# Logarithms of two heads of the stick-breaking branch in one step, with the branch weights and VectorE's order around them moved

**Trace summary.** One profiled execution on the slowest core, in us unless ns is written; L12 is line 12 of the kernel. 1 busy time (PEld: TensorE's weight loads), 2 busy tenths in 40 slices (PEclk: granted clock), 3 DMA queues, 4 the chain that ended last, 5 costly groups with the idle time before them and its releaser, 6 DMA issues.

```text
span 701.5 us, 9825 instructions
## 1 busy us (share of the span) xinstructions
PE 675.5 (96%) x4003; PEld 391.1 (56%) x4003; DVE 248.4 (35%) x534; ACT 190.9 (27%) x295; POOL 3.6 (1%) x8
## 2 busy tenths in 40 slices
PE   8999999999999999999999999899999999998995
PEld 6999777767777854444444344344344343453433
DVE  5753667667687662112112112121121120210113
ACT  5443576588554511011011011010110110100112
POOL 0010000000000000000000000000000000000000
PEclk9999999999999999999999999999999999999999
DMA  8898741283669999999999999999999999999993
GB/s 317 291 283 251 255 143 59 98 305 116 180 229 384 411 339 384 422 403 429 427 426 426 427 425 426 425 427 424 429 426 426 426 426 428 427 426 420 419 394 121
DMA packets 47527, 243.71 MB, mean 347 GB/s; under 512 B 10433, under 2 KB 13689, under 8 KB 34041
## 3 DMA queue, kind: packets, MB, share of 16 engines
q1 hardware_dynamic: 46888, 241.19, 86.7%
q0 software_dynamic: 448, 1.59, 0.6%
q10 hardware_dynamic: 144, 0.26, 0.1%
HBM read 241.96 MB, written 1.07 MB: 346 GB/s over the span
## 4 chain that ended last, share of the span: by engine, by line
PE 77%; DMA 12%; DVE 5%; issue 2%; ACT 2%; SPq 0%; DVEq 0%; ACTq 0%
PE bank L1849 28%; DMA unit<-in_w 12%; PE bank L1913 11%; PE bank L1486 7%; PE bank L1487 7%; PE bank L1488 7%; PE bank L1828 5%; PE bank L1927 2%; PE bank L1928 2%; DVE low L353 2%; PE bank L1860 1%; PE bank L1887 1%; DMA gmix<-in_g_mix 1%; PE bank L1738 1%; PE bank L1526 1%
## 5 line engine op out<-in xcount | busy, mean ns | idle before, releaser
L1849 PE MATMUL bank<-unit,xT 128*64 128x512 f32 x1008 | 229.9, 602 | 11.1 <-DMA unit<-in_w 6.9
L1849 PEld LDWEIGHTS bank<-unit,xT 128*64 128x64 f32 x1008 | 75.9, 138 | 149.0 <-issue 146.4
L1913 PE MATMUL bank<-unit,hidT 128*64 128x512 f32 x480 | 106.3, 595 | 0.4 <-DMA unit<-in_w 0.4
L1486 PE MATMUL bank<-high,hT_hi 128*128 128x512 f32 (+2 forms) x208 | 79.8, 384 | 1.8 <-DVE low L353 1.5
L1487 PE MATMUL bank<-low,hT_hi 128*128 128x512 f32 (+2 forms) x208 | 77.3, 372 | 0.0
L353 DVE TENSOR_TENSOR low<-unit,high 128x2048 fp32r<-128x2048 f32 (+1 forms) x34 | 70.8, 2099 | 18.1 <-ACT high L348 18.1
L1913 PEld LDWEIGHTS bank<-unit,hidT 128*64 128x64 f32 x480 | 33.6, 137 | 61.5 <-issue 60.0
L1488 PE MATMUL bank<-high,hT_lo 128*128 128x512 f32 (+2 forms) x176 | 65.1, 370 | 0.0
L348 ACT ACTIVATE high<-unit 128x2048 fp32r<-128x2048 f32 (+1 forms) x34 | 59.1, 1757 | 20.0 <-DMA unit<-in_w_in 10.3
L1355 DVE TENSOR_TENSOR y_lo<-bank,y_hi 128x512 fp32r<-128x512 f32 x30 | 20.8, 692 | 94.5 <-ACT y_hi L870 94.5
L851 ACT ACTIVATE sg<-bank,slot_rs 128x512 f32<-128x512 f32 x16 | 11.0, 687 | 150.7 <-DVE slot_rs L1318 150.7
(11 more groups left out here) (262 smaller groups left out, 668.4 us busy)
## 6 DMA issues: line engine op xcount, KB each, us to landing
unit<-in_w SPq DMA_DIRECT2D x78, 2048.0 KB, 27.1
unit<-in_w SPq DMA_DIRECT2D x26, 1024.0 KB, 10.8
unit<-in_w_gate SPq DMA_DIRECT2D x8, 2048.0 KB, 10.6
unit<-in_w SPq DMA_DIRECT2D x10, 512.0 KB, 18.8
unit<-in_w_in SPq DMA_DIRECT2D x2, 2048.0 KB, 15.7
unit<-in_w_o SPq DMA_DIRECT2D x2, 2048.0 KB, 11.4
unit<-in_w_in SPq DMA_DIRECT2D x6, 512.0 KB, 7.6
unit<-in_w_in SPq DMA_DIRECT2D x3, 1024.0 KB, 10.9
```

Source lines behind the costliest of these rows:

```text
L1486: mm(dst, a_hi, b_hi, start=first, stop=False)
L1849: last = mm(bank[4 + w][g * CAP:(g + 1) * CAP, :], xT[:, k, g * CAP:(g + 1) * CAP], up_rows(slots[2 * w + g], k), start=(k == 0), stop=(k ...
L1913: last = mm(bank[6 + n][g * CAP:(g + 1) * CAP, :], hidT[:, c, g * CAP:(g + 1) * CAP], rhs[:, c, n * BANK:(n + 1) * BANK], start=(c == 0), ...
```

**Timings so far.**

| what | us |
|---|---|
| time, median of 3 runs (lowest to highest) | 702.65 (701.99 to 703.77) |
| the profiled execution: its own time; its span | 703.28; 701.5 |
| TensorE busy over the span | 675.5 (96%) |
| VectorE; ScalarE busy over the span | 248.4; 190.9 |
| TensorE busy in 150 to 160; 160 to 170; 170 to 180; 180 to 190 | 8.94; 9.09; 10.00; 9.42 |
| DMA moved in 170 to 180; 180 to 190; 230 to 240 | 5; 302; 415 GB/s |
| a merge on VectorE (two operations); a tanh on ScalarE | 0.68 + 0.69; 0.69 |

**Task.**

```python
def stick_breaking_attention(q, k, v):
    ...
        z = jnp.einsum('bqhd,bkhd->bhqk', qc, k).astype(jnp.float32) * scale
        log_keep = jnp.where(strict, jax.nn.log_sigmoid(-z), 0.0)
        later = lax.cumsum(log_keep, axis=3, reverse=True) - log_keep
        w = jnp.where(strict, jnp.exp(jax.nn.log_sigmoid(z) + later), 0.0)
        return jnp.einsum('bhqk,bkhd->bqhd', w.astype(v.dtype), v)
...
        merged = jax.nn.sigmoid(h @ w_gate[l, 0]) * (branches[0] @ w_br[l, 0])
        for i in range(1, N_BRANCH):
            merged = merged + jax.nn.sigmoid(h @ w_gate[l, i]) * (branches[i] @ w_br[l, i])
        x = x + merged @ w_o[l]
        x = x + hierarchical_moe(rmsnorm(x, g_ffn[l]), w_route_group[l], b_route_group[l],
                                 w_route_expert[l], b_route_expert[l], w1[l], w3[l], w2[l])
```

**Modification.** ScalarE's small preloading activation behind step 7 is Ln in place of Exp. Step 9 takes abs, exp and ln of two heads: 10 as before, and 11 behind the step's high part (11's stood in step 10). The high part of branch C's projection weights moves from step 9 to step 10, ahead of that step's high part; its low part stays in step 10 on VectorE. On VectorE `front(10)` and `log_weights(9)` move from the start of step 9 to the end of step 8, `front(11)` from step 10 to the start of step 9, and in steps 9 and 11 the low part of the next gate weights comes before the merge.

```diff
@@ -747,6 +747,19 @@
                 else:
                     nc.scalar.activation(oT_hi[:].rearrange("p c t -> p (c t)"), turned_rows(b), ACT.Copy).then_inc(s["oTh"], 1)
 
+            def log_of_sums(st):
+
+                l = prob[st % 2][:, 1, :]
+                nc.scalar.activation(l, l, ACT.Ln, bias=unit1).then_inc(s["logs"], 1)
+
+            def branch_high(b):
+
+                u, w, hi, lo = branch_parts(b)
+                arrived(act, u)
+                if b == D_:
+                    act.wait_ge(s["br_rows"], 16)
+                nc.scalar.activation(hi, w, ACT.Copy).then_inc(s["brh"], 1)
+
             exponentials(0)
             for st in range(16):
                 b, h = divmod(st, 4)
@@ -756,22 +769,22 @@
                 keys_on_rows(st)
                 if b == C_BR and h == 0:
                     turned_high(1)
-                if ahead:
+                if ahead and ahead != 11:
                     exponentials(ahead)
-                if ahead and ahead // 4 == C_BR:
-                    l = prob[ahead % 2][:, 1, :]
-                    nc.scalar.activation(l, l, ACT.Ln, bias=unit1).then_inc(s["logs"], 1)
+                if ahead in (8, 9, 10):
+                    log_of_sums(ahead)
+                if st == 10:
+                    branch_high(C_BR)
                 if st < 15:
                     high_part(act, 7 + st // 2, st % 2)
+                if st == 9:
+
+                    exponentials(11)
+                    log_of_sums(11)
                 if st == 14:
                     high_part(act, 14, 1)
-                if st % 4 == 1:
-
-                    u, w, hi, lo = branch_parts(st // 4)
-                    arrived(act, u)
-                    if st // 4 == D_:
-                        act.wait_ge(s["br_rows"], 16)
-                    nc.scalar.activation(hi, w, ACT.Copy).then_inc(s["brh"], 1)
+                if st % 4 == 1 and b != C_BR:
+                    branch_high(b)
                 if st == 15:
                     turned_high(D_, 0)
 
@@ -786,7 +799,7 @@
                     nc.scalar.activation(lsum[:].rearrange("p a b t -> p (a b t)"), lsum[:].rearrange("p a b t -> p (a b t)"),
                                          ACT.Sqrt, bias=eps, scale=1.0 / HD).then_inc(s["brms"], 1)
 
-                    link(nc.scalar.activation(warm, unit1, ACT.Exp))
+                    link(nc.scalar.activation(warm, unit1, ACT.Ln))
             turned_high(D_, 1)
 
             for half in range(2):
@@ -1131,10 +1144,12 @@
                 ahead = st + 1 if st < 15 else None
                 if b in (B_, D_) and h == 0:
                     turned(b - 1)
-                if ahead:
+                if ahead and ahead not in (10, 11):
                     front(ahead)
-                if b == C_BR:
+                if b == C_BR and st != 9:
                     log_weights(st)
+                if st == 9:
+                    front(11)
                 if b == C_BR and h == 0:
                     turned(1)
                 if ahead and ahead // 4 == B_:
@@ -1158,12 +1173,18 @@
                 if b == D_ and st < 15:
                     low_part(dve, nc.vector, 7 + st // 2, st % 2)
                 if b >= 1 and st < 15:
+                    if st in (9, 11):
+                        low_part(dve, nc.vector, 7 + st // 2, st % 2)
                     merge(b - 1, h)
+                if st == 8:
+
+                    front(10)
+                    log_weights(9)
                 if st == 7:
                     low_part(dve, nc.vector, 10, 1)
                     head_squares_summed()
                     head_norms_end()
-                elif b != D_:
+                elif b != D_ and st not in (9, 11):
                     low_part(dve, nc.vector, 7 + st // 2, st % 2)
 
             def merged_low(t):
```

**Estimate beforehand.** TensorE was taken to set the pace, busy 37.45 of 40 us between 150 and 190. Its 1.5 us delay less 0.6 won made 0.9 us slower: 703.5 us, range 701.2 to 705.9.

**Effect.** Change in run time: +0.53%.

| | before | after |
|---|---|---|
| time, median (lowest to highest), us | 702.60 (701.54 to 703.77) | 706.53 (705.45 to 708.43) |
| ratio to before, 95% interval | | 1.0053 [1.0038, 1.0068] |
| span of the profiled execution, us | 701.5 | 705.8 |
| ScalarE instructions | 295 | 296 |

A forecast was written before the change was run, and what follows sets the result against it.

The forecast's parts named there:

- the first part: Steps 9 to 11: branch weights' low part 4.3 us later, VectorE 2.6 us later behind the softplus, TensorE 1.5 us later.
- the gain in step 8: Step 8: its table load goes, but the merge still waits for TensorE, so only about 0.6 us is won.
- my sum: Step 9 behind the low part: merge 1.37, table load 1.28, tanh 0.69, exponential 0.53, high part 1.89, ending at 168.9.
- The step on the tables: Steps 8 and 10, ScalarE: if Ln's table also holds Exp, three table loads of 1.28 us go.
- my strongest case for a clear loss: Steps 8 and 9: Ln's table lacks Exp, reloads cost about 1.3 us on each path, for 706 us.
- the credit for step 11: Step 11: the low part ahead of the merge gives back TensorE's wait of 0.58 us at 181.80.
- That little could be won: Between 150 and 190 us TensorE is busy 37.45 of 40, so little more than 2.5 us can be won.

**Why the prediction was wrong.**

**What was measured, and its cause.** I forecast 703.5 us, 0.9 us slower and within 0.3%, in a range of 701.2 to 705.9; it was 706.5, 0.53% slower. The main cause is a wait of VectorE for the split of branch C's projection weights. In the change ScalarE makes their high part in step 10, behind step 9's tanh, and VectorE still takes their low part ahead of head 11's softplus, so VectorE waits 4.31 us for the high part and all of head 11 is late: TensorE loses 2.4 us by the time it multiplies head 11 with the values. Behind that, step 11's low part ahead of its merge costs 1.7 us more in branch D, by the traces. With the low part of the branch weights moved into an idle gap of step 11 and the merge of step 11 put first again, and nothing else, the kernel took as long as before (703.23 against 703.32 us, ratio 0.9998, 0.9986 to 1.0011). So it is the pair that costs, the late high part and what VectorE has standing behind it: the high part alone, late as it still was in that run, cost nothing that could be measured.

**The mechanism of the first part was right, its size was not.** I had named the wait: the high part late, the low part behind it, then the softplus, and TensorE 1.5 us late at head 11's values. It was 2.4. Of the missing 0.9, 0.6 is the gain in step 8 from a table load fewer, which that 1.5 already took off and which never came: at the low part of step 10 TensorE stood 21.69 us behind head 8's suffix sums, 21.68 before. The rest is step 9's tanh, later than my sum because two more table loads stood ahead of it: the merge that it needs ended at 166.12, but ScalarE's second logarithm held the engine until 166.65. With three loads fewer the tanh came 0.41 us earlier.

**The step on the tables was wrong, and it cost time only through that wait.** I had built the sum on Ln's table holding Exp, so that three loads would go; by that sum the missing 0.9 above is this step's. The trace after shows Exp loading a table directly behind the Ln preload and again behind head 10's logarithm: eleven loads from step 7 to step 9 where the kernel before has ten from step 7 to step 10. The Trainium skill, "ScalarE: Activation LUTs", section "Table sets: the hidden batching unit", lists a set with both exp and ln, so that ln and then exp need one load; here the trace shows a load at each such switch, 1.28 us; which set was loaded it does not show. I had also made these reloads my strongest case for a clear loss, at 706 us. The time came out there, but not for that reason: with three loads fewer the kernel took 707.1 us, no less than the change, because ScalarE then waited 3.22 us for the merge ahead of the tanh, and with all eleven loads left and the two orders on VectorE taken out the loss was gone. Whether step 8 would have gained 0.6 us without its reload stays open: the run with fewer loads put other work of ScalarE, about 1.1 us, in its place. In the change the order hid that reload: it stood 1.28 us ahead of head 8's weights, but since the change takes head 9's log weights ahead of the low part, head 9's weights came 14.09 us behind head 8's suffix sums, 14.08 before.

**The step that failed outright was the credit for step 11.** I had counted TensorE's wait of 0.58 us for the low part as given back by taking that part ahead of the merge; in place of 0.6 won, 1.7 was lost. The wait did go, but the merge came later, and with it the tanh of step 11 that it releases: by 2.73 us in the change, by its trace against the run with the merge first. Steps 12 to 15 run a chain on ScalarE and VectorE (tanh, high part, low part, merge, tanh), 7.85 us from one tanh to the next at its shortest, that passes a late start on: of the 2.73 us, 1.92 are left at step 12's tanh and 1.69 at step 14's. About 1.0 us is absorbed, and TensorE meets the rest at branch D's projections. With the merge first again the kernel took 705.4 us in place of 706.5, and the stretch behind head 11's values was 80.42 us in place of 82.17, as before. Put on the kernel before by itself the same swap moved the tanh by 1.73 us and the time by nothing that could be measured (ratio 1.0002, 0.9990 to 1.0013). It costs more in the change because there VectorE has less idle time to put the low part into: before, its merge waited 1.38 us for TensorE's projection; with head 11 late and the merge first, 0.31 us. The merge had 1.07 us less to wait for, and the swap made the tanh 1.00 us later than it did on the kernel before.

**What held.** That little could be won, since TensorE was busy 37.45 of 40 us there: no run here was measurably faster than before. And that a delay here goes through to the end: from the experts' first product to the end of the span it was 443.9 to 445.8 us in all eight traces, while the mixers differed by up to 4.1 us.

**What to carry to other kernels.**

Before an operation is moved on one engine, ask which engine's next entry in order waits for it, and what else stands behind that entry: here a copy of 1.9 us, moved behind a tanh, stopped VectorE for 4.3 us ahead of work that was ready. A wait that shows on the busiest engine isn't a gain to be booked until the operation that gives way (here a merge that releases a tanh) is followed to the next step. Before building on two functions sharing a table, find the switch in a trace: it takes one row.

**What the runs showed of the hardware.**

- An Exp behind an Ln loaded a table of 1.28 us in every such place of this program, also when the Ln was only a preload of one column; Exp behind tanh needed none (in the change at 168.55, directly behind the tanh at 167.96).
- A table load that waits with its operation starts only when the wait has ended: step 9's load in the run with fewer loads began behind 3.22 us of idle time, with nothing else on the engine, so an idle engine did not hide it.
